# Edge values read from the next block, a folded pooling map and rotary queries turned by tokens, with a new written order

**Profile.** The page is one execution under the profiler, slowest core; times in us unless marked ns, Lnnn a source line. Parts: engine busy times, 40 slices in busy tenths (PEclk is TensorE's granted clock), DMA queues, the critical chain, the costliest instruction groups (busy, mean ns, idle before and its releaser), DMA issues.

```text
span 341.8 us, 8055 instructions; the slowest of 8 cores (335.2 to 341.8 us)
## 1 busy us (share of the span) xinstructions
PE 316.7 (93%) x2378; PEld 200.4 (59%) x2378; DVE 206.0 (60%) x448; ACT 210.3 (62%) x446; POOL 62.8 (18%) x129
## 2 busy tenths in 40 slices
PE   4997699979499999999999999999999999999990
PEld 2345356847355855776577556856677656865650
DVE  1327823798459588767875687355673566046635
ACT  2656884777425775577557757566657557675624
POOL 5535840126002121003000210020000000000002
PEclk9999999999879999999999999999999999999996
DMA  7996999799915945363345032410035002500113
GB/s 135 197 236 139 190 207 207 160 193 230 171 58 169 240 117 153 123 204 31 94 150 144 1 96 76 144 61 3 0 125 153 3 3 77 140 0 2 52 74 123
DMA packets 29227, 39.99 MB, mean 117 GB/s; under 512 B 19553, under 2 KB 20081, under 8 KB 29186
## 3 DMA queue, kind: packets, MB, share of 16 engines
q1 hardware_dynamic: 26594, 31.87, 34.6%
q0 software_dynamic: 2448, 7.08, 13.5%
q10 hardware_dynamic: 144, 0.52, 0.5%
HBM read 33.70 MB, written 8.39 MB: 123 GB/s over the span
## 4 chain that ended last, share of the span: by engine, by line
PE 79%; DMA 8%; issue 3%; ACT 3%; POOL 3%; DVE 2%; DVEq 0%; ACTq 0%; SPq 0%; POOLq 0%
PE bank L625 17%; PE bank L567 15%; PE bank L532 15%; PE bank L645 8%; PE bank L514 8%; PE bank L456 5%; DMA wo<-w_o 4%; DMA xt<-x 3%; PE bank L485 2%; PE bank L496 2%; PE bank L590 2%; DMA xt<-meta 1%; PE bank L507 1%; PE bank L542 1%; PE bank L464 1%
## 5 line engine op out<-in xcount | busy, mean ns | idle before, releaser
L763 ACT ACTIVATE pTb<-bank 128x512 bf16<-128x512 f32 x128 | 75.0, 598 | 31.9 <-PE bank L625 29.0
L625 PE MATMUL bank<-qr,keys 128*128 128x512 bf16 (+1 forms) x160 | 54.6, 357 | 0.0
L625 PE MATMUL bank<-qa,keys 128*128 128x512 bf16 (+1 forms) x160 | 54.5, 357 | 0.0
L645 PEld LDWEIGHTS bank<-Vaug,pTb 128*128 128x128 bf16 x512 | 38.6, 98 | 21.3 <-issue 0.2
L645 PE MATMUL bank<-Vaug,pTb 128*128 128x129 bf16 x512 | 48.2, 220 | 0.0
L1037 POOL TENSOR_SCALAR stat<-stat 128x1 f32<-128x1 f32 (+1 forms) x31 | 7.5, 242 | 210.5 <-DVE junk L1015 157.9
L977 DVE TENSOR_TENSOR y<-bank,y 128x512 f32<-128x512 f32 x28 | 19.3, 689 | 26.2 <-PE bank L567 26.2
L567 PE MATMUL bank<-wo,poT 128*128 128x512 bf16 x112 | 30.5, 396 | 4.3 <-DMA wo<-w_o 4.3
L823 DVE SCALAR_TENSOR_TENSOR xs<-xt,stat,gin 128x1024 bf16<-128x1024 f32 (+1 forms) x17 | 21.6, 1279 | 16.6 <-POOL stat L1040 16.5
L514 PE MATMUL bank<-wag,xnT 128*128 128x512 bf16 x128 | 30.2, 379 | 0.0
L532 PE MATMUL bank<-xnT,wpi 128*128 128x256 bf16 x256 | 29.9, 273 | 0.0
(11 more groups left out here) (121 smaller groups left out, 526.4 us busy)
## 6 DMA issues: line engine op xcount, KB each, us to landing
xt<-x SPq DMA_DIRECT2D x15, 512.0 KB, 7.4
y<-x SPq DMA_DIRECT2D x14, 512.0 KB, 4.3
out<-y SPq DMA_DIRECT2D x14, 512.0 KB, 2.8
rot<-rot_t SPq DMA_DIRECT2D x8, 384.0 KB, 6.0
wo<-w_o POOLq DMA_DIRECT2D x4, 512.0 KB, 14.1
wag<-w_ag POOLq DMA_DIRECT2D x2, 512.0 KB, 11.4
wpg<-w_pg POOLq DMA_DIRECT2D x2, 512.0 KB, 14.7
wpi<-w_pi POOLq DMA_DIRECT2D x2, 512.0 KB, 17.0
```

The costliest lines, as they stand in the source:

```text
L625: ins = e.matmul(s_bank(st)[:, cols], lhsT=keys[:, half, which], rhs=of(q), start=(half == 0 and k == 0), stop=(half == 1), skip_group_che ...
L645: ins = e.matmul(o_ap(p, hp, h, i, 0, 129), lhsT=pt[:, 256 * h + 128 * i:256 * h + 128 * i + 128], rhs=Vaug[:, m, 2 * hp + h, 0:129], star ...
L763: e.activation(out=pt[:, :], in_=s[:, 0:512], func=AF.Exp, scale=SCALE).then_inc(s_ex, 1)
```

**Old kernel.**

| | before |
|---|---|
| time, median of 3 runs (lowest to highest) | 342.62 us (342.56 to 343.22) |
| span of the profiled execution, slowest core | 341.8 us |
| median span and mean granted clock, die 0 and die 1 | 340.2 us, 0.982; 336.6 us, 0.993 |
| TensorE matmuls busy | 316.7 us (93%), 2378 instructions |
| TensorE weight loads busy | 200.4 us (59%) |
| VectorE busy | 206.0 us (60%), 448 instructions |
| ScalarE busy | 210.3 us (62%), 446 instructions |
| GpSimd busy | 62.8 us (18%) |
| moved by DMA | 39.99 MB, 117 GB/s on the mean |
| rotary tables | 8 transfers of 384 KB, 6.0 us to landing (median) |
| TensorE's longest idle waits | 4.8 us for normalised tiles (5 times), 4.5 us for the gains, 4.3 us for the output weights |

**Computes.**

```python
def pool_mixer(u, pool_w, pool_scale):
    ...                                   # per group: mean of a trailing window (2/4/8/16) minus the token
    pooled = jnp.stack(outs, axis=2).astype(u.dtype)
    mixed = jnp.einsum("blgc,gcd->blgd", pooled, pool_w)
    return mixed.reshape(B, L, D_POOL) * pool_scale

def hybrid_layer(h, ...):
    u = rmsnorm(h, norm_g) @ w_in
    pool_in, pool_gate, c_q, c_kv, k_r, attn_gate = jnp.split(u, SPLIT_POINTS, axis=-1)
    pool_out = silu(pool_gate) * pool_mixer(pool_in, pool_w, pool_scale)
    q = (rmsnorm(c_q, q_norm_g) @ w_q_b).reshape(B, L, 4, 192)
    q_nope, q_rope = q[..., :128], apply_rope(q[..., 128:], cos, sin)
    kv = (rmsnorm(c_kv, kv_norm_g) @ w_kv_b).reshape(B, L, 4, 256)
    k_nope, v = kv[..., :128], kv[..., 128:]
    k_rope = apply_rope(k_r, cos, sin)
    attn = mla_attention(q_nope, q_rope, k_nope, k_rope, v, chunk_id)   # block-causal by chunks
    mix = concat([pool_out, silu(attn_gate) * attn]) @ w_out
    return h + mix                        # then the final RMSNorm, meta tokens dropped
```

**Modification.** It has five parts. The edge block's values are no longer computed: the two halves of an edge step read the two ordinary value blocks on either side of it, and the exponential writes the probabilities into the other half of the partitions. The pooling map is multiplied into the pooling input weights once, at the start (wf), and the per-group map on TensorE goes. The rotary queries are computed with tokens on partitions and half the columns, rotated there, and then transposed (qt), by TensorE for groups 0 to 2 and by DMA behind that; their tables shrink to 256 columns per group. The latents of tiles 0 to 6 are read from PSUM without a copy to SBUF, and VectorE evicts the transposes of tiles 0, 1, 2 and 4 in place of ScalarE. The written order up to group 2 is a new one.

```diff
-ON_PE = (..., "qr", "v", "ga", "pim", "pi", "pg", "pm", "ot", "op", "lot", "lop")
+ON_PE = (..., "qr", "qt", "v", "ga", "wf", "pim", "pi", "pg", "ot", "op", "lot", "lop")
 XT_DMA = 7
+XT_DVE = (0, 1, 2, 4)
+RAW_PS = 7
+QT_DMA = 3
 LATENT = {
-    ... 0.44, "ctr1": 0.48, "v1": 0.57, "v2": 0.64, "v0": 0.76, "qa0": 0.8, "qa1": 0.88, "qr0": 0.92, "qr1": 0.94}
+    ... 0.44, "ctr1": 0.48, "v0": 0.57, "v1": 0.64, "v2": 0.76, "qa0": 0.8, "qa1": 0.88, "qr0": 0.58, "qr1": 0.72, "qt": 0.9}
 EARLY = """
-    sq0 gb1 sq1 gb2 rot0 xs0 gb0 load0 xtr0 xs1 sq2 xtr1 xs2 lat0 load1 cn0 xs3 xtr2 sq3 lat1 lat2 sq4 xtr3 rot1
-    cn1 ctr0 cn2 xs4 load2 ctr1 ctr2 wa0 lat3 wa1 load3 xtr4 v02 qr00 qr01 sq5 sq6 lat4 xs5 load4 v00 xtr5 xs6
-    xtr6 qa01 sq7 lat5 cn3 lat6 ctr3 ga10 cn4 ctr4 ga01 v01 load6 v12 cn5 qa11 ga00 qa00 qr10 ctr5 cn6 pg00 ga11
-    qa10 v20 ctr6 pg01 qr11 sq8 pim qr20 sc000 qa20 pi00 pi01 xtr7 pv000 xtr8 sc001 xs7 sc010 xs8 sq9 sc011 win00
-    pv001 v10 win01 v21 win02 mean00 qr21 v11 lat7 win03 lat8 pi10 sc100 pv010 xs9 ao00 pi11 mean01 ctr7 pv011 cn7
-    sc101 cn8 ctr8 sc102 ao01 pm00 ot0 sc103 pm01 sc110 qa30 win10 pv100 qa31 win11 pv101 qr30 pv102 y sc111 v31
-    pg11 mean10 pv103 load5 ao10 v30 op000 win12 op001 win13 v22 mean11 pg10 qa21 pm10 sc112 xtr9 ssq0 op010 qr31
-    op011 fin0 pm11 pv110 xs10 sq10 xtr10 v32 sc113 ssq1 pv111 fin1"""
+    sq0 sq1 gb2 xs0 gb0 load1 rot1 xs1 gb1 rot0 sq2 xtr0 lat0 xtr1 xs2 load0 load2 cn0 sq3 lat1 xtr2 ctr0 xs3
+    cn1 cn2 lat2 sq4 xtr3 xs4 ctr1 sq5 ctr2 wa0 wa1 xtr4 xs5 lat3 qr00 qa00 lat4 cn3 load3 qr01 sq6 sq7 y xtr5
+    ga00 cn4 v00 xs6 load4 ga10 xtr6 sq8 ga01 qt0 lat5 load6 ctr3 lat6 cn5 ctr4 qr10 qa01 xtr7 pg00 cn6 qa10
+    qr11 ctr5 ga11 v01 qa11 qt1 wf5 xtr8 wf4 wf2 wf7 wf0 wf1 wf3 qr20 ctr6 wf6 pg01 xs7 xs8 v10 ot0 pim pi00
+    sc000 qr21 pi01 sc001 win00 sc010 qt2 win01 pv000 sc011 v11 sc100 qa20 pv001 sq9 v20 sc101 ao00 lat7 lat8
+    pi10 mean00 pv010 sc102 v21 win02 xtr9 win03 pm00 sc103 pv011 ctr7 mean01 cn7 cn8 xtr10 pi11 ao01 qr30 load5
+    pm01 ctr8 sc110 pv100 sq10 v30 pv101 pg10 win10 pg11 xs9 sc111 win11 qr31 win12 pv102 qa30 qa21 ao10 pv103
+    op000 op001 op010 v31 xs10 sc112 ssq0 mean10 win13 pm10 pv110 op011 qt3 ssq1 fin0 fin1 mean11 sc113 pm11
+    pv111 qa31"""
 HOT = {
-    ("xtr", 0): 8, ("lat", 1): 4, ("v", 1, 0): 2, ("wa", 0): 2, ...
+    ("xtr", 0): 8, ("lat", 1): 4, ("wa", 0): 2, ...
@@ TensorE
-                    for half in range(2):
-                        for c in range(2):
-                            ins = e.matmul(bank[:, 256 * half:256 * half + 256], lhsT=wqr[:, c, hp, half, :],
-                                           rhs=cqT[p % 2][:, c, :], start=(c == 0), stop=(c == 1))
+                    for c in range(2):
+                        ins = e.matmul(bank[:, 0:256], lhsT=cqT[p % 2][:, c, 128 * i:128 * i + 128], rhs=wqr[:, c, :],
+                                       start=(c == 0), stop=(c == 1))
+                elif kind == "qt" and on_pe(ev):
+                    e.wait_ge(s_qr, 2 * p + 2)
+                    for i in range(2):
+                        for h in range(4):
+                            ins = e.transpose(out=unit_bf(b)[:, 4 * i + h, :], in_=qrot[i][:, 128 * h:128 * h + 128],
+                                              identity=ident[:])
+                elif kind == "wf":
+                    for g in range(4):
+                        ins = e.matmul(bank[:, 128 * g:128 * g + 128], lhsT=wpiT[:, g, 128 * c:128 * c + 128],
+                                       rhs=wp[:, g, :], start=True, stop=True)
-                elif kind == "pm":
-                    e.wait_ge(s_pld, 4 * p + 2 * k + 2)
-                    for g in range(2):
-                        ins = e.matmul(bank[:, 256 * g:256 * g + 256], lhsT=wp[:, 2 * k + g, :],
-                                       rhs=pld[:, 2 * k + g, :], start=True, stop=True)
@@ TensorE, edge step of pv
                             for i in range(2):
                                 ins = e.matmul(o_ap(p, hp, h, i, 0, 129), lhsT=pTd[edge_no[st] % 2][:, h, i, :],
-                                               rhs=Vedge[:, p % 3, 2 * hp + h, 0:129], start=False, stop=True,
+                                               rhs=Vaug[:, m + i, 2 * hp + h, 0:129], start=False, stop=True,
@@ ScalarE
+                    if t in XT_DVE:
+                        continue
@@
-                    e.activation(out=lraw[t % 2][0:M, :], in_=bank[0:M, 0:448], func=AF.Copy).then_inc(emptied[b], 1)
+                    if t < RAW_PS:
+                        raw = bank
+                    else:
+                        ...
+                elif kind == "wf" and ev[1] % 2 == 0:
+                    e.activation(out=wpi[:, c, :], in_=bank[:, 0:512], func=AF.Copy).then_inc(emptied[b], 1)
@@ VectorE
+                    e.tensor_copy(out=xn_of(t), in_=unit_bf(b)[:, :, 0:M]).then_inc(emptied[b], 1)
@@
-                    e.tensor_tensor(out=tcs[:].rearrange("q s t -> q (s t)"), in0=bank[:, 0:512],
-                                    in1=rot[p % 2][:, 0:512], op=ALU.mult).then_inc(emptied[b], 1)
+                    e.tensor_tensor(out=tcs[:], in0=<bank 0:256 read twice>, in1=<rot, read for each head>, op=ALU.mult)...
-                        ins = e.tensor_tensor(out=qr[p % 3][r, hp, 256 * h:256 * h + 256], in0=tcs[r, 0, :],
-                                              in1=tcs[r, 1, :], op=ALU.add)
+                        ins = e.tensor_tensor(out=to[:, :, :, 32 * h:32 * h + 32], in0=by[:, 0, :, :, 32 * h:32 * h + 32],
+                                              in1=by[:, 1, :, :, 32 - 32 * h:64 - 32 * h], op=ALU.add)
@@ mean and pm
-                        e.scalar_tensor_tensor(out=pld[:, g, :], in0=(tb[:, g - 1, 16:272] if g % 2 else ta[:, g, 16:272]),
+                        e.scalar_tensor_tensor(out=pooled(g), in0=pooled(g),
                                                scalar=1.0 / WIN[g], in1=pin[:, g, 16:272], op0=ALU.mult, ...
-                        ins = e.scalar_tensor_tensor(out=poT[p % 2][:, 2 * k + g, :], in0=bank[:, 256 * g:256 * g + 256],
+                        e.scalar_tensor_tensor(out=poT[p % 2][:, g, :], in0=pooled(g), scalar=psc[:, g:g + 1],
@@ GpSimd
-                        weights(wpi, wpi_d, d_wpi, 2)
+                        e.wait_ge(s_cn, 1)
+                        ...
+                        for q in range(2):
+                            e.dma_start(out=wpiT[:, 2 * q:2 * q + 2, :],
+                                        in_=wpiT_d[:, 2 * q:2 * q + 2, :]).then_inc(d_wpi, 16)
@@ the DMA queue of SyncE
+                elif kind == "qt" and not on_pe(ev):
+                    for i in range(2):
+                        e.dma_start_transpose(out=qr[p % 3][:]...[:, :, 128 * i:128 * i + 128],
+                                              in_=qrot[i][:, :]).then_inc(d_qt[p % 2], 16)
```

More of the change, by code:

```diff
@@ L84, in latents @@
         kind, t = what[k][:2]
-        if kind in ("sq", "xs") and t > NT or kind == "xtr" and t >= XT_DMA:
+        if kind in ("sq", "xs") and t > NT or kind == "xtr" and t >= XT_DMA or k == "v2" and p < NP - 1:
             continue
@@ L116, in on_pe @@
         return e[1] == NP - 1
+    if e[0] == "qt":
+        return e[1] < QT_DMA
     return e[0] in ON_PE
@@ L168, in schedule @@
     ev += [("add", i, hf) for i in range(2) for hf in range(2)] + [("last", 0), ("last", 1)]
-    for k in ("sq", "xs", "xtr", "lat", "cn", "ctr", "qr", "win", "mean", "pm", "ssq", "fin", "op", "sc", "pv", "ao"):
+    for k in ("sq", "xs", "xtr", "lat", "cn", "ctr", "qr", "qt", "win", "mean", "pm", "ssq", "fin", "op", "sc", "pv", "ao"):
         mine = [e for e in ev if e[0] == k]
@@ L205, in build_nc @@
     wag_d = din("w_ag", (128, 8, 512))
-    wpi_d = din("w_pi", (128, 8, 512))
+    wpiT_d = din("w_piT", (128, 4, D))
     wpg_d = din("w_pg", (128, 8, 512))
@@ L311, in build_nc @@
         qa = [sb("qa%d" % i, (128, 2, 2, 256), BF16) for i in range(AHEAD + 1)]
-        rot = [sb("rot%d" % i, (128, 768), F32) for i in range(2)]
+        rot = [sb("rot%d" % i, (128, 256), F32) for i in range(2)]
         tcs_at = lo[0]
-        tcs = sb("tcs", (128, 2, 256), F32)
+        tcs = sb("tcs", (128, 2, 4, 64), F32)
         ident_f = sb("ident_f", (128, 130), F32, at=tcs_at)
         qr = [sb("qr%d" % i, (128, 2, 512), BF16) for i in range(AHEAD + 1)]
+        qrot = [sb("qrot%d" % i, (128, 512), BF16) for i in range(2)]
         sga = [sb("sga%d" % i, (128, 2, 512), F32) for i in range(2)]
@@ L346, in build_nc @@
         d_aoT = [sem("d_aoT%d" % i) for i in range(2)]
+        d_qt = [sem("d_qt%d" % i) for i in range(2)]
         (d_grow, d_ident, d_psc, d_gfin, d_rotm, d_wlat, d_wlat2, d_wag, d_wpi, d_wpg, d_wo, d_wqT, d_wkT, d_wqr,
@@ L391, in o_ap, with pooled @@
             return obank[h][:, 130 * i + lo_:130 * i + hi_]
+        def pooled(g):
+            return tb[:, g - 1, 16:272] if g % 2 else ta[:, g, 16:272]
         def s_bank(st):
@@ L505, in pe @@
```

(118 more changed lines are left out.)

130 lines of the change are left out of this document (62 added, 68 removed).

**Forecast.** TensorE's columns were taken to bound the kernel from about 100 us on, transfers and chains of small steps before. 5.2 us of columns plus 2.8 us early gave 8.0 us: 334.6 us, range 328.5 to 340.5.

**Outcome.** The kernel now needs 1.1% less time.

| | before | after |
|---|---|---|
| time, median (lowest to highest) | 343.1 us (342.56 to 343.72, 6 runs) | 339.51 us (337.76 to 342.12, 6 runs) |
| ratio, 95% interval | | 0.9885 [0.9851, 0.9918] |
| span of the slowest core | 341.8 us | 337.7 us |
| mean span of the 8 cores | 338.4 us | 332.2 us |
| TensorE / VectorE / ScalarE busy | 316.7 / 206.0 / 210.3 us | 313.0 / 200.8 / 208.3 us |

The kernel became faster: the medians differ by 3.6 us, and the ratio is 0.9885. In the profiled executions the mean core became faster by 6.2 us and the slowest by 4.1 us, and the spread of the cores grew: before, the slowest stood 3.4 us above the mean, after 5.5 us. The other executions bear the spread out: over the six of the changed kernel the slowest core stands 4.8 us above the mean core, over 13 of the kernel before on another chip 3.0 us.

What follows compares the result with a forecast made beforehand.

Steps and rivals of the forecast that it cites:

- The new transposes fall to the DMA queue ..., so I count no new wait: After 100 us: rotary-query transposes go to the DMA queue and VectorE's part gets narrower, so no added wait was counted.
- the half-clock stretch behind the old wait for output weights: Group 0's projection, before 100 us: 16 matmuls behind the 4.3 us wait take 6.27 instead of 3.46 us.
- Half of these 7.1 us back, less 0.7: Before 100 us: half the output-weight wait and fallen-clock loss returns, less 0.7 us for the fold's longer chain: 2.8 us.
- The folding of the pooling map into its weights: At the start: the fold's longer chain costs about 0.7 us; its added work about equals what the removals save.
- 5.2 us of columns after 100 us: Groups 2 to 7: removed map, rotary-query and value matmuls save TensorE 6 x 0.43 + 4 x 0.65 = 5.2 us.
- The strongest other side: Early: folding chain and VectorE's added evictions starve TensorE by 10 us, clock falling again: about 347 us; slower given 0.08.

**Why the prediction was right in its direction and too large in its size.**

The forecast was 334.6 us, 8.0 us below the 342.6 us first measured for the kernel before; measured were 339.51 against 343.1 us, 3.6 us less.

**Main cause of the outcome.** The change makes TensorE's part shorter and lets it reach group 2 earlier, together 9.8 us on the mean core, and gives 3.6 us of that back in group 2 (8.0 us on the slowest core, which sets the time). There the output projection of group 1 stands for 5.8 us, for its attention output that comes transposed by DMA, and then runs at half clock. The transposes were late because SyncE's queue stood at an earlier job, and they took longer to land (4.7 us from the second one's issue on the mean core, against 2.9 us with the job moved), with that job's load and store issued just ahead of them. With that one job (the final norm of tile 1: a residual load that waits for tile 0's store, and a store) moved behind the transposes on the queue and nothing else changed, the kernel took 333.5 us against 343.5 for the one before, and the wait was gone on all eight cores. That the job's place is the cause is shown; how much is the queue's standing (2.4 of the 4.6 us by which the transposes landed earlier, mean core) and how much the slower landing (1.8 us) is read from the traces and not separated by a run. On the slowest core the wait and the half clock add up to 5.8 + 2.9 = 8.7 us, and its group 2 was 8.4 us longer than without them.

**"The new transposes fall to the DMA queue ..., so I count no new wait" was the step that failed.** It put at nothing a cost that came to 3.6 us on the mean core and 8.0 us on the slowest. I looked at the engines' load and not at the order on the queue. Four things of the new order and of the new transposes come together: tile 10's transpose stands ahead of its normalisation and holds the queue for 7.5 us; the rotary transposes add 3.2 us of issue to the burst behind it; tile 0's store, issued at 104.5 us, has not landed when the next job asks for its buffer, which holds the queue 5.9 us more; and TensorE comes to the transposed output 5.9 us after it is complete, where the kernel before left at least 7.5 us. Moving tile 10's transpose alone gave 334.1 us, which the noise does not tell from 333.5; turning group 3's rotary queries on TensorE instead gave 336.0 us, with a new wait of 1.5 to 1.7 us for a bank on every core. Each shortens the delay; neither removes it on all cores. The Trainium skill, page "DMA: Bandwidth & Descriptors", section "Anatomy of one DMA — SWDGE (gpsimd) path", says that the DMA engines wait on no semaphore and that the wait happens on the issuing sequencer before dispatch. The trace agrees, for SyncE's queue: its 5.9 us of waiting for the store delayed transposes that had nothing to do with that store.

**The clock.** The forecast had the half-clock stretch behind the old wait for output weights: 6.27 instead of 3.46 us for 16 matmuls. That stretch went and another came: after 5.8 us without a matmul the slowest core runs from 120 to 127 us at a mean granted clock of 0.59 of 2.4 GHz (0.50, which is 1.2 GHz, for the first 3.5 us of it), about 2.9 us lost (7 us times 0.41). The Trainium skill, page "TensorE: Matmul & The Clock Gate", section "Part 1: The HAM clock gate (the "warmup" mystery)", puts the gate as "the default state is throttled, and activity releases the throttle". This trace agrees, for TensorE works without a pause from 120 us on and the clock is back at 1.00 from 127 us.

**"Half of these 7.1 us back, less 0.7": 2.8 us counted early, 6.6 us measured.** This term was too small, and its mechanism covered a part only. The 4.3 us of waiting for the output weights and the 2.8 us of fallen clock that it halved were those of the slowest core; over the eight cores that wait was 1.4 us on the mean, and became 0.3. Over 80 to 104 us the clock had been below 1.00 on four cores (0.86 to 0.93), and was 1.00 on all eight after. A wait of 1.4 to 1.6 us for the eviction of values by ScalarE, which every core had, went as well, and one of 1.5 to 3.0 us for tiles transposed by DMA came. With the residual loads put back to where they were, on top of the moved job, group 2's start came 1.7 us later, so they carry about a quarter. The rest goes with the written order, by count and not by experiment: work of 45.6 us (columns at 2.4 GHz, dummy matmuls included) instead of 42.8 stands ahead of the first score step, which comes at 62.4 instead of 62.0 us; from there to group 2 the kernel before spent 41.1 us on 33.5 us of columns, the changed one 34.1 us on 29.9. So of the 7.0 us by which that stretch shrank 3.6 are columns, most of them moved ahead of it, and 3.4 are waits and clock. The folding of the pooling map into its weights, counted at 0.7 us, costs TensorE 0.7 to 1.7 us of waiting for the transposed weights.

**"5.2 us of columns after 100 us": right in kind, 3.2 us measured.** Of the 5.2, group 2 should have brought 1.1; with the new wait taken away it brought 0.5, and in that run every core has two short new waits for a bank there, 0.4 and 0.2 us. From group 3 to the end 4.1 were counted (3.84 by exact columns, for the last group keeps its third value product) and 3.2 came. That columns are the time there is shown: 18 matmuls of 512 columns put back, 3.84 us, lengthened that stretch by 3.8 us. Why the taking away brought 0.6 us less than the putting back costs is open. Groups 4 and 5 brought 1.1 and 0.9 us, as counted; group 3 brought 0.6 of 1.1, groups 6 and 7 0.2 and 0.3 of 0.4 each. But for 0.6 us on one core TensorE shows no wait over 0.2 us in the stretch, in either kernel.

**The strongest other side**, that the folding of the pooling weights and VectorE's added evictions starve TensorE early (about 347 us), did not come. A starved stretch with a fallen clock did, one group later and from the queue.

**What to carry to other kernels.**

A DMA queue is an engine with a written order of its own. When a change adds jobs to it, or moves an event across it, read the queue's timeline: for each job its wait, and for each transfer that the busiest engine needs, when its input is ready and when it is issued. Put a job that waits for a landing behind those whose result is needed soon. And look at all cores: this wait was 0.4 us on one and 5.8 us on another, and the mean core's gain (6.2 us in the profiled executions) is not the gain of the slowest (4.1 us).

**What the runs showed of the hardware that was not expected.**

A 512 KB store took 2.7 us to land (median of the kernel before), and 5.2 us in the changed kernel, in which a 512 KB load goes out on the same queue less than 1 us ahead of nearly every one; all eight cores show it (2.6 to 2.8 and 5.1 to 5.4 us). The kernel before divides in the same way: of the first 12 stores of each core, the 23 with a load less than 1.6 us ahead took 5.5 us (median), the other 73 took 2.7 us. In the run with 18 matmuls added, the one store of each core whose load was long gone landed in 2.6 to 3.3 us, the others in 5.3 us. Against it stands that the same store took 3.8 to 5.1 us in the changed kernel, with a 16 KB packet of the instruction queue beside it. That the load is the cause was not tried by itself. The DMA transposes of the attention output went from 2.5 to 3.2 us to landing before (medians by core) to 4.3 to 5.0 us after. From group 3 on TensorE waited for one of them once, 0.6 us on one core of eight, so it cost next to nothing there.

The clock did not fall behind every wait: the core with 5.8 us of waiting had 0.80 as its mean granted clock from 110 to 125 us, those with 2.9 to 3.8 us had 0.89 or 1.00, those with less than that 1.00. Of three cores with the same wait of 2.9 us two had 0.89 and one 1.00.
